# A weight stream fetched with at most six slots on their way, in pairs down to the last four slots

### What does this kernel compute?

```python
h = rms_norm(x, norm_mix_pre)
z = h @ w_in                                   # 2048 x 3328, split among four mixers
y_a = gmlp_mixer(za, ...) @ a_w_out            # each mixer ends in a 512 x 2048 product
y_b = sliding_window_attention(q, k, v, b_sinks) @ b_w_out
y_c = multiscale_pool(zc, c_w_map, c_scale)
y_d = conformer_conv(zd, ...)                  # ends in @ d_w_out
merged  = sigmoid(h @ w_gate[0] + b_gate[0]) * y_a      # four gates, each 2048 x 2048
merged += sigmoid(h @ w_gate[1] + b_gate[1]) * y_b
merged += sigmoid(h @ w_gate[2] + b_gate[2]) * y_c
merged += sigmoid(h @ w_gate[3] + b_gate[3]) * y_d
x = x + rms_norm(merged @ w_o, norm_mix_post)
h2 = rms_norm(x, norm_ffn_pre)
gu = h2 @ w_ffn_in                             # 2048 x 11264
f = (silu(gu[..., :D_FF]) * gu[..., D_FF:]) @ w_ffn_out # 5632 x 2048
x = x + rms_norm(f, norm_ffn_post)
```

### What does the change do?

The stream is fetched in pairs down to its last four slots (123 pairs instead of 119; of the last four slots, the last one still in four pieces). Every DMA of the stream now waits for the landing of the last DMA that ends four or more slots ahead of it. The wait for the release of the ring's slots stays as it was.

```diff
-TAIL = (1,) * 12
-IN_FLIGHT = 3
+TAIL = (1, 1, 1, 1)
+REMAIN = 4
...
                 if s + n > RING:
 
                     sp.wait_ge(slot_done, s + n - RING)
-                if g >= len(groups) - len(TAIL):
-
-                    first, _, value = groups[g - IN_FLIGHT]
+                ended = [before for before in groups[:g] if before[0] + before[1] <= s - REMAIN]
+                if ended:
+
+                    first, _, value = ended[-1]
                     sp.wait_ge(landed[first % RING], value)
```

### Where does the old version spend its time?

How to read it: one execution, slowest core, us unless ns; L and a number is a source line. 1 busy time by engine, 2 the same in 40 slices (tenths; PEclk the granted TensorE clock), 3 DMA queues, 4 the chain that set the end, 5 groups by cost and what they waited for, 6 DMA issues and landing times.

```text
span 794.9 us, 6116 instructions; the slowest of 8 cores (792.2 to 794.9 us)
## 1 busy us (share of the span) xinstructions
PE 599.8 (75%) x2633; PEld 235.5 (30%) x2633; DVE 127.9 (16%) x295; ACT 88.3 (11%) x158; POOL 3.2 (0%) x9
## 2 busy tenths in 40 slices
PE   2999997777767867786798667777667677787787
PEld 2454432222222212231233232323223232323234
DVE  3029430310040022004711000010100000000011
ACT  2001241110010021012121000010100000000021
POOL 1000000000000000000000000000000000000000
PEclk9999999999999897998789997999998997877788
DMA  8999999999999999999999999999999999999996
GB/s 265 329 338 343 341 341 342 348 341 337 342 343 337 349 340 339 339 350 336 341 344 340 341 345 334 340 344 338 341 341 334 339 340 336 336 343 337 322 317 217
DMA packets 20088, 265.65 MB, mean 334 GB/s; under 512 B 2239, under 2 KB 2239, under 8 KB 3165
## 3 DMA queue, kind: packets, MB, share of 16 engines
q1 hardware_dynamic: 19728, 263.73, 97.7%
q10 hardware_dynamic: 333, 1.53, 0.7%
HBM read 264.72 MB, written 0.52 MB: 334 GB/s over the span
## 4 chain that ended last, share of the span: by engine, by line
DMA 76%; PE 18%; DVE 3%; ACT 1%; issue 1%; DVEq 0%; SPq 0%; ACTq 0%
DMA ring<-weights 75%; PE psum L757 8%; PE psum L735 5%; PE psum L744 3%; PE psum L960 1%; DMA x<-x_window 1%; DVE stats L504 1%; PE psum L770 0%; PE psum L912 0%; ACT mixers L336 0%; DVE h_tok L631 0%; DVE ht_region L656 0%; DVE x L660 0%; PE psum L927 0%; DVE h_tok L638 0%
## 5 line engine op out<-in xcount | busy, mean ns | idle before, releaser
L757 PE MATMUL psum<-ring,cmap_region 128*64 128x512 f32 x704 | 189.8, 692 | 64.8 <-DMA ring<-weights 63.7
L757 PE MATMUL psum<-ring,ht_region 128*64 128x512 f32 x576 | 155.9, 658 | 49.4 <-DMA ring<-weights 49.2
L960 PE MATMUL psum<-ring,mixers 128*64 128x256 f32 x704 | 94.4, 428 | 33.5 <-DMA ring<-weights 18.7
L757 PEld LDWEIGHTS psum<-ring,cmap_region 128*64 128x64 f32 x704 | 57.5, 156 | 191.2 <-issue 130.9
L757 PEld LDWEIGHTS psum<-ring,ht_region 128*64 128x64 f32 x576 | 46.5, 148 | 144.5 <-DMA ring<-weights 74.3
L336 ACT ACTIVATE mixers<-psum 64x512 f32<-64x512 f32 (+3 forms) x66 | 34.6, 528 | 412.3 <-PE psum L757 341.2
L960 PEld LDWEIGHTS psum<-ring,mixers 128*64 128x64 f32 x704 | 56.4, 153 | 68.3 <-ACT mixers L336 21.5
L735 PE MATMUL psum<-ring,ht_region 128*128 128x512 f32 (+1 forms) x160 | 64.9, 567 | 1.1 <-DVE ht_region L537 0.8
L624 DVE TENSOR_TENSOR g_sum<-psum,g_tmp 64x512 f32<-64x512 f32 x16 | 10.9, 683 | 213.6 <-ACT g_tmp L336 213.6
L688 DVE TENSOR_TENSOR mixers<-psum,mixers 64x512 f32<-64x512 f32 x11 | 7.5, 683 | 230.3 <-ACT mixers L336 230.3
L735 PEld LDWEIGHTS psum<-ring,ht_region 128*128 128x128 f32 x160 | 31.1, 196 | 34.2 <-issue 32.2
(11 more groups left out here) (118 smaller groups left out, 176.3 us busy)
## 6 DMA issues: line engine op xcount, KB each, us to landing
ring<-weights SPq DMA_DIRECT2D x119, 2048.0 KB, 38.5
ring<-weights SPq DMA_DIRECT2D x11, 1024.0 KB, 9.6
x<-x_window SPq DMA_DIRECT2D x1, 1024.0 KB, 8.7
cmap_region<-pool_map ACTq DMA_DIRECT2D x1, 1024.0 KB, 15.1
ring<-weights SPq DMA_DIRECT2D x4, 256.0 KB, 6.2
out<-h_tok SPq DMA_DIRECT2D x2, 256.0 KB, 2.1
vecs<-vectors ACTq DMA_DIRECT2D x1, 410.0 KB, 8.9
rows<-spread_rows ACTq DMA_DIRECT2D x1, 60.0 KB, 11.1
```

The lines of the kernel that those rows point to most:

```text
L757: last_mm = mm(psum[half, bank, :], lhs[:, k, OWN], slot[:, i * NW:i * NW + NW], start=k == 1 or (k == 0 and bias_row is None), stop=k >= ...
L960: last_mm = mm(psum[half, c, 0:HW], f_t[:, j % 2, i, :], slot[:, at:at + HW], start=j == 0 and i == 0, stop=j == FC - 1 and i == SLOT_KT - 1)
```

### How fast was the old version?

| | before |
|---|---|
| time, median of 2 runs | 796.65 us (795.34 to 797.96) |
| the profiled execution: its own time | 796.73 us |
| its span on the slowest core (all: 792.2 to 794.9) | 794.9 us |
| moved by DMA | 265.65 MB, mean 334 GB/s |
| share of the span that the weights' queue was busy (16 engines) | 97.7% |
| TensorE matmul, busy | 599.8 us (75%) |
| VectorE, ScalarE, busy | 127.9 us (16%), 88.3 us (11%) |
| chain that ended last | DMA 76%, TensorE 18%, VectorE 3% |

### What was predicted before the run?

The prediction took the weight stream to bound the kernel: mid-run unchanged at 341 GB/s, 1.9 us gained in the tail, the last 4.44 us of matmuls unchanged. So 796.65 less about 2 us gave 794.5 us, 8 times in 10 between 785 and 803.

### Did it help?

New time over old: 1.0074, so slower.

The changed kernel takes 804.19 us (median of 14 runs, 799.13 to 816.38) against 797.57 us (13 runs, 795.34 to 800.85); the ratio is 1.0074, 95% interval 1.0047 to 1.0102. That is some 6 us more where 2 us less was forecast.

What follows compares the result with a forecast made beforehand.

Steps and rivals of the forecast that it cites:

- What bounds the kernel: Whole kernel: the weight stream bounds it, DMA engines fully busy at 341 GB/s in mid-run, then 4.44 us of matmuls.
- A gain of 1.9 us in the tail: Stream's end: pairs and a deeper queue lift three windows at 316, 287 and 288 GB/s to 341, saving 1.9 us.
- The last two slots' matmuls, 4.44 us, stay: After the last landing: the matmuls of the last two slots still take 4.44 us, unchanged.
- I expect the 341 GB/s to stay: Mid-run: four to six slots queued instead of some 12 keep the rate at 341 GB/s; shorter landing time gains nothing.
- The strongest way to the other side: Whole stream: faster engines run dry awaiting the slowest, 331 GB/s, about 23 us longer, 820 us; slower by over 2%: 0.08.

### Why was the prediction wrong?

The prediction was 794.5 us, within 785 to 803, on the ground that mid-run stays as it is and the tail gains 2 us. The kernel went from 797.57 to 804.19 us (ratio 1.0074, interval 1.0047 to 1.0102). The cause has two parts, of about equal size. The new tail, pairs down to the last four slots, holds the cores back on average: the mean span of the 8 cores rose from 793.53 to 796.28 us, and with the new tail alone, no wait in mid-run, it rose to 795.98, while twelve single slots queued nearly as deep left it at 793.68. And the shorter queue in mid-run lets single pairs of neighbouring cores fall behind: the slowest core lay 2.79 us above the mean before and 5.67 us after, and the time is that of the slowest core.

- **What bounds the kernel: right.** The weight stream bounds it; after the change 82% of the chain of waits is weight DMAs, against 75% before.
- **"A gain of 1.9 us in the tail": right in kind, half the size.** The prediction took it from three slow windows of the old tail (316, 287 and 288 GB/s against 341). The tail is faster now (329 GB/s instead of 320 over the 30 us behind the landing of slots 236 and 237, the last before the tail, on the slowest core of each execution), and the last twelve slots land in 35.7 us instead of 36.7, mean of the cores: 1.0 us.
- **"The last two slots' matmuls, 4.44 us, stay": the step that failed in the tail.** It took what follows the last wait as fixed, though the change regrouped the DMAs ahead of it. Single slots had let TensorE work off each as it landed. A pair counts as landed only when both of its slots are there, and then six slots' matmuls and the spread of the last norm's gain stand before the end, 12.3 us on the slowest core. What this costs goes with the clock granted to TensorE: in the profiled execution of the changed kernel the four cores with a granted clock of 1.00 (2.4 GHz) in the tail ended 6.9 to 7.7 us behind the last landing, the four at 0.81 (a mean between 1.2 and 2.4 GHz) 9.5 to 10.6 us; before, all eight were at 0.81 and took 6.3 to 7.5 us. The slowest core had 1.00, so the pile did little to the time of that execution. Over all cores the stretch from the last landing to the end went from 7.0 to 8.6 us, more than the 1.0 us gained. Over the timed runs, pairs in place of singles at nearly the same depth cost 2.3 us in the mean of the cores (795.98 against 793.68 us, with 793.53 before; ratios to the kernel before 1.0036 and 1.0014). In the traces of these two kernels 1.8 us of difference lies behind the last landing on the cores at 0.81, and 0.9 us over all cores (8.7 us against 7.8). The rest isn't located: the traces have it ahead of slot 237 (752.4 us against 751.0), where both kernels issue the same DMAs, so there it can't be told from scatter.
- **"I expect the 341 GB/s to stay" in mid-run: failed, on single pairs of cores only.** From 600 to 720 us core 3 moved 333 GB/s, against 342 before, while core 4 moved 339. In the profiled execution this was the whole loss of the slowest core: slot 237 landed on it at 758.7 us, against 751.0 on the slowest core before, and from there to the end it took 42.7 us against 43.9. With the new tail throughout, the slowest core lay 3.28 us above the mean without any wait in mid-run, 3.78 with 8 to 10 slots queued, 5.67 with 4 to 6 (the change), and 8.06 with 2 to 4; the last took 810.44 us, ratio 1.0144. The order is that of the depth, and its ends lie clearly apart; from one depth to the next the difference is 0.9 to 2.5 standard errors, and the last figure is from four runs. The late cores tend to be neighbours: the correlation of a core with its neighbour (0/1, 2/3, 4/5, 6/7) was 0.32 before, 0.64 after and 0.89 with 2 to 4 slots; in the other five kernels it was 0.10 to 0.54. With the old tail the wait in mid-run alone cost less, 1.0023 (1.0000 to 1.0045), and put the slowest core 1.0 us further from the mean, against 2.4 us with the new tail; so how much of the 2.9 us is due to the queue by itself is known only to within a factor of two or so.
- **The strongest way to the other side: named, with another mechanism and too large a price.** It said that the faster engines run dry while the slowest finishes, 820 us. At the depth of the change the engines of the two slow cores, 2 and 3, were busy 100 and 99% of the time at 334 and 333 GB/s, so most of their loss was in longer transfers; with 2 to 4 slots queued idle engines were 1 to 2%, of a loss of 5%. And keeping the 16 engines within 3 us of each other did not by itself slow a core: the fastest core of that kernel took 793.4 us.

The slow cores' being neighbours fits what the Trainium skill says in "HBM Reference", section "Specifications (TRN2)": the two cores of a domain share its 716 GB/s, about 358 each. The traces agree that the two of a pair are slow together (324 and 324 GB/s with 2 to 4 slots queued, beside 340 on core 4). By the page's figure alone the weights' queue (263.73 MB) would take 737 us, an estimate, at 358 GB/s; no core here held more than about 342 over a long stretch. Why a shorter queue brings such a pair down more often was not tried and stays open.

That a landing is that of the last of 16 engines is also in the Trainium skill, "DMA: Bandwidth & Descriptors", section "Why a DMA increments its semaphore by 16 and not by 1": the engines finish independently, and only the full 16 mean that all data has landed. The trace agrees: 16 counts for each weight DMA, and for slots 236 and 237 the first and the last of them lay 9.2 us apart before and 8.6 us after, mean of the cores.

### What carries over to other kernels?

At the end of a stream ask what the consumer still has to do when each DMA lands, not only when the last byte comes: larger DMAs there trade a steady trickle of work for a pile behind the last landing, and here that cost some 2 us on the cores whose granted clock was 0.81. A rate that a few windows show below the rest is no loss until the tail as a whole is measured; here three windows promised 1.9 us, and the tail landed 1.0 us faster. Where all cores stream and the slowest sets the time, look at the spread of the cores and at which of them are slow together: a queue deep enough for most cores, as the one of 2 to 4 slots here, can still be too short for the worst pair.

### What did the runs show of the hardware?

- The 16 engines of a core drift apart on a long stream: with some 12 slots queued, the first and the last landed the same pair 4 us apart near 100 us and 9.2 us apart (7 to 12, by core) at slot 237. The old tail, with three single slots on their way, brought them to 1.5 us in 37 us. No run shows a worth of that in itself: twelve singles that ended 6.0 us apart took the same time within the interval (1.0014, 0.9996 to 1.0032).
- Queues of 12, 4 to 6 and 2 to 4 slots all leave an undisturbed core at 337 to 342 GB/s (600 or 620 to 720 us); what the depth changes is how far a pair of neighbouring cores can fall below it (333 to 335, then 324 GB/s over 100 us or more).
